# Three of eight conditioning rows through TensorE, the modulation split over VectorE and ScalarE, transposes in five banks

## The chip, the cores and the metric

The kernel runs on one core of one Trainium2 chip. The metric is the device time of one execution in microseconds (us). A core has TensorE (PE in the profile; its weight loads are PEld), VectorE (DVE), ScalarE (ACT), GpSimd (POOL) and SyncE (SP, which here only issues transfers). All times in the text are us from the start of the profiled span, unless they are durations.

## The reference

One layer of a decoder trunk, on 512 tokens of 1024 channels, in float32. The part around the change is the adaLN conditioning and the first modulated norm:

```python
c_act = jax.nn.silu(c)                                   # (1, 1024)
mod = c_act @ w_ada[0] + b_ada[0]                        # (1, 6*1024)
sh1, sc1, g1, sh2, sc2, g2 = jnp.split(mod, 6, axis=-1)
h = rmsnorm(x, norm1_g) * (1.0 + sc1) + sh1
proj = h @ w_in                                          # 1024 -> 2048
...   # gated conv and causal pooling, w_out, residual with g1
...   # second modulated norm (sh2, sc2), router, top-2 of 16 experts, residual with g2
return rmsnorm(x, final_g)
```

`w_ada` is 1024 by 6144. Each of its six column blocks j of 1024 (j = 0 is `sh1`, j = 1 is `sc1`) is needed as a sum over 1024 rows, weighted by `c_act`. Blocks 0 and 1 are needed before the first projection can start.

## The kernel before, in words

**Conditioning.** A block j of `w_ada` lies in SBUF as eight chunks k of 128 rows by 1024 columns (128 partitions, 1024 elements each). `ada(j, k)` on VectorE (line 808) does `acc[:, j % 2] += chunk_k * c_act[:, k]`, one instruction on 128x1024; each waits for the one before it (`ada_ok`) and for the transfer of its chunk (`ada1_in[...]`). `c_act[:, k]` holds one factor for each partition. After eight of them every partition holds a partial sum. `row_sums(j)` on TensorE (lines 1296 to 1305) adds up the 128 partitions: for each k a matmul with 128 columns of `acc` as the stationary operand and a column of ones as the moving one, which puts channel k*128+p into partition p of `bank[7]`. In float32 each such matmul is two instructions in the trace. Chunks 4 to 7 of block 0 lie in ring slot 1, chunk k at `ring_k[1][:, k - 4, :]`; their transfers are `ada1_in[2]` (chunks 4 and 5) and `ada1_in[3]` (6 and 7). Block 1 follows with `ada1_in[4]` to `ada1_in[9]`.

With `ADA_POOL_FROM = 8` VectorE does all 16 instructions of blocks 0 and 1; the code in which GpSimd takes some of them is there and issues none.

**x.** ScalarE scales the rows of x by the inverse root (`xn_rows`, line 554). TensorE transposes them, 8 channel blocks k by 4 token blocks, 32 instructions (line 1290), into seven PSUM banks in turn; ScalarE copies each full bank to `yT[:, k]` (line 558).

**Order on TensorE.** It is written out by hand and TensorE runs it in order: transposes, `row_sums(0)` (`ada_ok` 8), then four matmuls of 128x512 whose result nobody reads (line 1314, into `bank[5]`, each waiting for one more `ada_ok`), then `row_sums(1)` (`ada_ok` 16), then the projection. VectorE reads the sums into `mod1` (lines 830, 831).

**Modulation and split.** `modulate(k)` makes `yT[:, k] = yT[:, k] * mod1[1] + mod1[0]` in place: k = 0, 1, 2, 4 on VectorE (line 842), 3 and 5 on ScalarE (line 571), 6 and 7 on GpSimd (line 449). Each operand of a matmul is split in a rounded high part and a low remainder: ScalarE makes the high part of the moving operand (`norm_high`, line 576), VectorE the low one (`norm_low`, line 838, signal `rhs_low`); for the stationary operand ScalarE makes the high part (`split_half`, line 566, `lhs_high`) and GpSimd the low one (line 456, `lhs_low`), half a tile (four k) at a time.

**Projection.** 16 tiles n of 128 output channels; each is 8 k by 3 matmuls on 128x512 (line 1343). Tile 0 waits at each k for `rhs_low` and at k = 0 and 4 for `lhs_low`. After it come the later tiles, the output projection, the router and the 16 experts, each waiting for what the one before it made.

**GpSimd's order.** Constants, the modulation of k = 6 and 7, `bias_row(2)` (waits for `acc_used` 1, the end of `row_sums(0)`; clears `acc[:, 0]` and fetches a row of biases), and then its `lhs_low` parts.

**Transfers.** SP issues x, blocks 0 and 1 of `w_ada`, then `w_in` by column groups v, C, h, B, the router, and later blocks. `B` goes to ring slot 1 and waits until block 0's chunks there have been used.

Of the kernel before, what the change touches and what calls it, by code (L numbers as in the profile page):

```python
# [19 lines left out]
def hybrid_block(nc, x, c, w_in, conv_w, pool_w, pool_scale, w_out, norm1_g, norm2_g,  # L20
# [21 lines left out]
    with ctx:  # L42
# [3 lines left out]
        def sem(name):  # L46
# [81 lines left out]
        low_k = [ring_low[:, s, :].rearrange("p (k n) -> p k n", k=4) for s in range(6)]  # L128
        ring_w = [ring[:, s, :].rearrange("p (k n) -> p k n", k=KD) for s in range(6)]
# [11 lines left out]
        pool_early = sem("pool_early")  # L141
# [39 lines left out]
        last_stored, low_rows, all_rows, fin_stat, fin_sq, fin_root, res_ok, out_in = (  # L181
            sem(n) for n in ("last_stored", "low_rows", "all_rows", "fin_stat", "fin_sq", "fin_root", "res_ok", "out_in"))
# [23 lines left out]
        ADA_POOL_FROM = 8  # L206
        EARLY = ADA_POOL_FROM + KD
        pool_acc = ring_k[1][:, ADA_POOL_FROM - 4, :] if ADA_POOL_FROM < KD else None
        POOL_SUMS = max(2 * (KD - ADA_POOL_FROM) - 1, 0)
        MOD_ACT, MOD_POOL = (3, 5), (6, 7)  # L210
# [6 lines left out]
        def channel_full(k):  # L217

            if k in MOD_ACT:
                return hT_act, MOD_ACT.index(k) + 1  # L220
            if k in MOD_POOL:
                return pool_early, POOL_SUMS + MOD_POOL.index(k) + 1
            return hT_full, k + 1 - sum(a < k for a in MOD_ACT)
# [54 lines left out]
        def _(sp):  # L278
# [122 lines left out]
        def _(pool):  # L401
# [35 lines left out]
            for k in range(ADA_POOL_FROM, KD):  # L437
                if k == ADA_POOL_FROM:
                    pool.wait_ge(cact_ok, 1)
                pool.wait_ge(ada1_in[k // 2], 16)  # L440
                row = ring_k[1][:, k - 4, :]
                nc.gpsimd.tensor_scalar(row, row, c_act[:, k:k + 1], None, ALU.mult).then_inc(pool_early, 1)
                if k > ADA_POOL_FROM:
                    pool.wait_ge(pool_early, 2 * (k - ADA_POOL_FROM))
                    nc.gpsimd.tensor_tensor(pool_acc, pool_acc, row, ALU.add).then_inc(pool_early, 1)
            pool.wait_ge(mod1_ok, 2)
            for k in MOD_POOL:
# [1113 lines left out]
```

## Time and profile before

| | us |
|---|---|
| median of 3 runs | 558.0 (557.53 to 558.38) |
| the profiled execution, its own time | 557.8 |
| its span | 556.2 |
| busy in the span: PE, DVE, ACT, POOL | 468.2, 469.7, 312.5, 129.3 |
| first instruction of the projection on TensorE | 43.01 |

The profile is of one execution. A busy engine is one that runs an instruction; a wait is put down to the releaser that came last. Where several engines take turns, the share of busy time says little, and the question is which wait ends last at a given place. The span leaves 1.6 us of the execution's time outside.

### The profile page before, as it was taken

The numbers are of one execution on the slowest core, as the hardware profiler recorded it, in microseconds if no ns is written. First come the engines' busy times: TensorE is split into PE (matmuls) and PEld (weight loads), VectorE is DVE, ScalarE is ACT, GpSimd is POOL, SyncE is SP. The second block draws the span as 40 slices with busy tenths as digits, with TensorE's granted clock in tenths as the row PEclk, the third lists the DMA queues.
The fourth block names the chain that finished last, engine by engine and source line by source line (L and its number), as shares of the span: only waits on it lengthen the run. The fifth ranks groups of instructions, "written<-read, shape, count | busy, mean of one in ns | idle before, by whom it ended". The sixth has DMA issues, their size and how long they took to land.

```text
span 556.2 us, 6420 instructions
## 1 busy us (share of the span) xinstructions
PE 468.2 (84%) x2259; PEld 376.4 (68%) x2259; DVE 469.7 (84%) x481; ACT 312.5 (56%) x408; POOL 129.3 (23%) x123
## 2 busy tenths in 40 slices
PE   0369999999899982789999999999999999999600
PEld 0337777777677761577788888888888888888400
DVE  1986579997778787869999999999999999998756
ACT  5534332222426354467687878778787778776102
POOL 3025345665354312001010102101020010000240
PEclk9987999999999997689999999999999999999855
DMA  8999814846945534296999999999999999934384
GB/s 319 411 382 379 325 62 151 300 166 254 385 169 199 229 121 181 79 340 241 365 370 399 410 408 412 410 413 412 413 410 412 413 412 412 410 122 176 109 293 165
DMA packets 47542, 167.40 MB, mean 301 GB/s; under 512 B 3584, under 2 KB 4128, under 8 KB 47520
## 3 DMA queue, kind: packets, MB, share of 16 engines
q1 hardware_dynamic: 40928, 144.00, 67.2%
q0 software_dynamic: 6384, 22.57, 10.6%
q10 hardware_dynamic: 208, 0.54, 0.3%
q8 instruction: 13, 0.21, 0.1%
q14 instruction: 9, 0.07, 0.0%
HBM read 154.52 MB, written 12.58 MB: 300 GB/s over the span
## 4 chain that ended last, share of the span: by engine, by line
PE 70%; DVE 15%; issue 4%; DMA 3%; POOL 3%; ACT 2%; POOLq 0%; SPq 0%; DVEq 0%; ACTq 0%
PE bank L1429 45%; PE bank L1343 13%; PE bank L1385 5%; DVE acc L808 4%; PE bank L1419 3%; POOL low L456 2%; DVE ring_low L913 2%; DMA ring<-in_w_ada_dram 2%; DVE low L919 1%; PE bank L1368 1%; DVE yT L1064 1%; PE bank L1452 1%; DMA ring<-y_rows,slot_main 1%; PE bank L1330 1%; DVE ring L1263 1%
## 5 line engine op out<-in xcount | busy, mean ns | idle before, releaser
L1429 PE MATMUL bank<-ring_low,high 128*128 128x512 f32 x384 | 121.0, 395 | 0.0
L913 DVE TENSOR_TENSOR ring_low<-ring,low 128x2048 fp32r<-128x2048 f32 x48 | 108.1, 2281 | 1.2 <-ACT low L659 1.2
L913 DVE TENSOR_TENSOR ring_low<-ring,high 128x2048 fp32r<-128x2048 f32 x48 | 108.2, 2281 | 0.0
L659 ACT ACTIVATE high<-ring 128x1024 fp32r<-128x1024 f32 x96 | 97.2, 1056 | 10.1 <-PE bank L1429 9.9
L659 ACT ACTIVATE low<-ring 128x1024 fp32r<-128x1024 f32 x96 | 96.9, 1056 | 6.2 <-PE bank L1429 6.1
L1429 PEld LDWEIGHTS bank<-ring_low,high 128*128 128x128 f32 x384 | 73.4, 191 | 16.0
L808 DVE SCALAR_TENSOR_TENSOR acc<-ring,c_act,acc 128x1024 f32<-128x1024 f32 x48 | 73.3, 1527 | 8.1 <-DMA ring<-in_w_ada_dram 4.3
L1429 PE MATMUL bank<-high 128*128 128x512 f32 x192 | 62.5, 407 | 5.5 <-issue 2.8
L1429 PE MATMUL bank<-low,high 128*128 128x512 f32 x192 | 62.1, 401 | 3.8 <-DVE low L1164 3.1
L1343 PE MATMUL bank<-high 128*128 128x512 f32 x128 | 54.2, 424 | 7.2 <-POOL low L456 7.2
L1429 PE MATMUL bank<-low 128*128 128x512 f32 x192 | 60.3, 392 | 0.0
L1429 PE MATMUL bank<-high,low 128*128 128x512 f32 x192 | 60.1, 395 | 0.0
L456 POOL TENSOR_TENSOR low<-ring,high 128x512 fp32r<-128x512 f32 x32 | 49.6, 1551 | 43.0 <-ACT high L566 43.0
L566 ACT ACTIVATE high<-ring 128x512 fp32r<-128x512 f32 x32 | 20.2, 631 | 65.7 <-PE bank L1343 62.4
L1343 PE MATMUL bank<-high,low 128*128 128x512 f32 x128 | 50.6, 396 | 0.0
L1343 PE MATMUL bank<-low,high 128*128 128x512 f32 x128 | 50.6, 395 | 0.0
L1429 PEld LDWEIGHTS bank<-high 128*128 128x128 f32 x192 | 35.7, 193 | 13.0 <-issue 4.2
L1429 PEld LDWEIGHTS bank<-low,high 128*128 128x128 f32 x192 | 35.3, 190 | 10.8 <-DVE acc L1128 3.3
L1429 PEld LDWEIGHTS bank<-high,low 128*128 128x128 f32 x192 | 36.6, 191 | 8.1
L1429 PEld LDWEIGHTS bank<-low 128*128 128x128 f32 x192 | 36.3, 189 | 8.0
L476 POOL DMA_DIRECT2D y_rows<-acc x15 | 8.5, 570 | 137.0 <-DVE acc L1128 137.0
L1343 PEld LDWEIGHTS bank<-high 128*128 128x128 f32 x128 | 24.5, 192 | 15.6 <-POOL low L456 6.8
(191 smaller groups left out, 664.2 us busy)
## 6 DMA issues: line engine op xcount, KB each, us to landing
ring<-in_w_gate_up_dram SPq DMA_DIRECT2D x32, 2048.0 KB, 12.0
ring<-in_w_down_dram SPq DMA_DIRECT2D x16, 2048.0 KB, 12.4
ring<-in_w_ada_dram SPq DMA_DIRECT2D x8, 2048.0 KB, 10.7
ring<-in_w_in_dram SPq DMA_DIRECT2D x8, 1024.0 KB, 16.1
y_rows<-acc POOLq DMA_DIRECT2D x15, 512.0 KB, 7.0
ring<-in_w_ada_dram SPq DMA_DIRECT2D x6, 1024.0 KB, 14.0
ring<-in_w_out_dram SPq DMA_DIRECT2D x2, 2048.0 KB, 8.0
x_sb<-in_x_dram SPq DMA_DIRECT2D x4, 512.0 KB, 5.0
```

The lines of the kernel that those rows point to most:

```text
L456: nc.gpsimd.tensor_tensor(wsplit[1][:, b % 2], lhs_half(b), as_f32(wsplit[0][:, b % 2]), ALU.subtract).then_inc(lhs_low, 1)
L476: pool.dma_start(y_dram[e * P:(e + 1) * P, :], y_sb[e % 2]).then_inc(stored[e % 2], 16)
L566: nc.scalar.activation(wsplit[0][:, b % 2], lhs_half(b), ACT.Copy).then_inc(lhs_high, 1)
L659: nc.scalar.activation(to, ring_k[slot_of(kind, e, odd, k // 4)][:, k % 4, :], ACT.Copy).then_inc(piece_high, 1)
L808: V.scalar_tensor_tensor(out=acc[:, j % 2, :], in0=ring_k[ADA_SLOTS[j][k // 4]][:, k % 4, :], scalar=c_act[:, k:k + 1], in1=acc[:, j % 2, ...
L913: V.tensor_tensor(two(low_k[slot][:, k:k + 2, :]), two(ring_k[slot][:, k:k + 2, :]), as_f32(pair_high[at]), ALU.subtract).then_inc(pair_lo ...
L919: V.tensor_tensor(hT[1][:, i, :], wout_half(h, i), as_f32(hT[0][:, i, :]), ALU.subtract).then_inc(rhs_low, 1)
L1064: ins = V.tensor_tensor(onehot[:, :, e:e + 2, :], q.unsqueeze(3).to_broadcast([P, NT, 2, P]), iota_1[:].unsqueeze(1).unsqueeze(1).to_broad ...
L1343: last = mm(bank[n % 4][:], wsplit[w][:, b % 2, k % 4, :], hT[h][:, k, :], start=k == 0 and q == 0, stop=k == KD - 1 and q == 2)
L1385: last = mm(bank[n % 4][:], wsplit[r][:, b % 2, i % 4, :], hT[w][:, i, :], start=i == 0 and q == 0, stop=i == KD - 1 and q == 2)
L1419: last = nc.tensor.transpose(bank[5 + k // 4][:, (k % 4) * P:(k % 4 + 1) * P], xg[i][:, k * P:(k + 1) * P], ident[:])
L1429: last = mm(bank[to + h][:], left[a][:, k, :], w[:, h * HALF:(h + 1) * HALF], start=k == 0 and q == 0, stop=k == (KD if kind == GU else KF ...
```

## The change

1. `ADA_ROW_FROM = 5`. VectorE sums chunks 0 to 4 of block 0 (five instructions in place of eight) and all eight of block 1. Chunks 5, 6 and 7 go to TensorE: for each, two matmuls with the stationary operand `c_act[:, k:k+1]` (128 rows, one column) and 512 columns of the chunk as the moving one, accumulated in one row of `bank[5]` and `bank[6]`. They stand ahead of the transposes in TensorE's order.
2. ScalarE copies that row (two copies of 1x512) to `row_sb`, one partition of `mixbuf`, after its copies of `yT` (`row_ok`).
3. `row_sums(0)` waits for `row_ok` and `ada_ok` 5 and gets a second matmul for each k: the stationary operand is 128 columns of the one-partition row, the moving one a single one. The four matmuls whose result is not read wait for `ada_ok` 9 to 12 now and `row_sums(1)` for 13.
4. The transposes use five banks in turn, since `bank[5]` and `bank[6]` hold the row; from k = 5 on each waits for ScalarE's copy of the bank.
5. GpSimd modulates nothing: k = 7 goes to ScalarE, k = 6 to VectorE.
6. In the last stage, `combine_rows`, the adds of the low rows are ordered by VectorE's own chain of waits in place of a semaphore of their own.

```diff
-        ADA_POOL_FROM = 8
-        EARLY = ADA_POOL_FROM + KD
-        MOD_ACT, MOD_POOL = (3, 5), (6, 7)
+        ADA_ROW_FROM = 5
+        EARLY = ADA_ROW_FROM + KD
+        MOD_ACT = (3, 5, 7)
+        XT_BANKS = 5
...
                 if m == "B":
-                    sp.wait_ge(ada_ok, ADA_POOL_FROM)
-                    if ADA_POOL_FROM < KD:
-                        sp.wait_ge(acc_used, 1)
+                    sp.wait_ge(ada_ok, ADA_ROW_FROM)
+                    if ADA_ROW_FROM < KD:
+                        sp.wait_ge(row_pe, 1)
...
-            pool.wait_ge(mod1_ok, 2)
-            for k in MOD_POOL:
-                pool.wait_ge(xT_ok, k + 1)
-                nc.gpsimd.tensor_scalar(yT[:, k, :], yT[:, k, :], mod1[:, 1, k:k + 1], mod1[:, 0, k:k + 1],
-                                        ALU.mult, ALU.add).then_inc(pool_early, 1)
...
-                nc.scalar.activation(yT[:, k, :], bank[k % (KD - 1)][:], ACT.Copy).then_inc(xT_ok, 1)
+                nc.scalar.activation(yT[:, k, :], bank[k % XT_BANKS][:], ACT.Copy).then_inc(xT_ok, 1)
+            if ADA_ROW_FROM < KD:
+                act.wait_ge(row_pe, 1)
+                for h in range(2):
+                    nc.scalar.activation(row_sb[:, h * HALF:(h + 1) * HALF], bank[5 + h][0:1, :], ACT.Copy).then_inc(row_ok, 1)
...
             modulate(5)
             norm_high(3)
             split_half(1)
-            for k in range(4, KD):
+            norm_high(4)
+            modulate(7)
+            for k in range(5, KD):
                 norm_high(k)
...
             modulate(4)
-            for k in range(3, KD):
+            norm_low(3)
+            modulate(6)
+            for k in range(4, KD):
                 norm_low(k)
...
+            pe.wait_ge(cact_ok, 1)
+            for k in range(ADA_ROW_FROM, KD):
+                pe.wait_ge(ada1_in[k // 2], 16)
+                for h in range(2):
+                    last = mm(bank[5 + h][0:1, :], c_act[:, k:k + 1], ring_k[1][:, k - 4, h * HALF:(h + 1) * HALF],
+                              start=k == ADA_ROW_FROM, stop=k == KD - 1)
+            if ADA_ROW_FROM < KD:
+                last.then_inc(row_pe, 1)
...
             for k in range(KD):
-                if k == KD - 1:
-                    pe.wait_ge(xT_ok, 1)
+                if k >= XT_BANKS:
+                    pe.wait_ge(xT_ok, k + 1 - XT_BANKS)
...
                     last = mm(to, acc[:, j, cols], ones[:, 0:1], start=True, stop=not two)
                     if two:
-                        last = mm(to, pool_acc[:, cols], ones[:, 0:1], start=False, stop=True)
+                        last = mm(to, row_sb[:, cols], ones[0:1, 0:1], start=False, stop=True)
...
-            pe.wait_ge(ada_ok, ADA_POOL_FROM)
-            if ADA_POOL_FROM < KD:
-                pe.wait_ge(pool_early, POOL_SUMS)
+            pe.wait_ge(ada_ok, ADA_ROW_FROM)
+            if ADA_ROW_FROM < KD:
+                pe.wait_ge(row_ok, 2)
             row_sums(0)
             pe.wait_ge(xT_ok, KD)
             for k in range(KD - 4, KD):
-                pe.wait_ge(ada_ok, ADA_POOL_FROM + k)
+                pe.wait_ge(ada_ok, ADA_ROW_FROM + k)
                 mm(bank[5][:], ident[:], gate_bc[:, 0:HALF], start=True, stop=True)
```

TensorE's rows before, from its start to tile 0 of the projection. `work` is the first of the scaled x tiles, `ident` the identity; L1290 are the transposes, L1302 `row_sums`, L1314 the matmuls that nobody reads. One row stands here for one float32 matmul, which is two instructions in the trace (a transpose is one).

```order
L1282 MATMUL bank7<-ident,prm 128x32 [waits prm_in,const_ok]
L1290 MATMUL bank0<-ident,work 128x128 [waits prmT_ok,xn_ok]
...
L1290 MATMUL bank0<-ident,work 128x128 [waits xT_ok]
...
L1302 MATMUL bank7<-ones,acc 128x1 [waits ada_ok,cact_ok,const_ok]
L1302 MATMUL bank7<-ones,acc 128x1 x7
L1314 MATMUL bank5<-gate_bc,ident 128x512 [waits ada_ok,xT_ok]
L1314 MATMUL bank5<-gate_bc,ident 128x512 [waits ada_ok] x3
L1302 MATMUL bank7<-ones,acc 128x1 [waits ada_ok]
```

The same place in the changed kernel: L1279 are the one-row matmuls on chunks 5, 6 and 7, L1289 the transposes, L1300 and L1302 the two matmuls of each k of `row_sums(0)` (`mixbuf` is `row_sb`), L1312 the matmuls that nobody reads.

```order
L1273 MATMUL bank7<-ident,prm 128x32 [waits prm_in,const_ok]
L1279 MATMUL bank5<-ring,c_act 1x512 [waits ada1_in2,cact_ok]
L1279 MATMUL bank6<-ring,c_act 1x512
L1279 MATMUL bank5<-ring,c_act 1x512 [waits ada1_in3]
...
L1289 MATMUL bank0<-ident,work 128x128 [waits prmT_ok,xn_ok]
...
L1300 MATMUL bank7<-ones,acc 128x1 [waits row_ok,ada_ok,const_ok]
L1302 MATMUL bank7<-ones,mixbuf 128x1
...
L1312 MATMUL bank5<-gate_bc,ident 128x512 [waits ada_ok,xT_ok]
L1312 MATMUL bank5<-gate_bc,ident 128x512 [waits ada_ok] x3
L1300 MATMUL bank7<-ones,acc 128x1 [waits ada_ok]
```

Six matmuls moved in ahead of the transposes, eight into `row_sums(0)`, and that now waits for `row_ok` of ScalarE.

ScalarE's rows before, from the last copy of a transposed bank on: L566 is `split_half`, L576 `norm_high`, L571 `modulate`.

```order
L558 ACTIVATE yT<-bank0 128x512 [waits xT_pe]
L566 ACTIVATE high<-ring 128x512 [waits win_in00]
L576 ACTIVATE high<-yT 128x512 [waits hT_full] x2
L571 ACTIVATE yT<-yT,mod1 128x512 [waits xT_ok,mod1_ok]
...
L566 ACTIVATE high<-ring 128x512 [waits win_in01]
L576 ACTIVATE high<-yT 128x512 [waits hT_full]
L576 ACTIVATE high<-yT 128x512 [waits hT_act]
L576 ACTIVATE high<-yT 128x512 [waits pool_early] x2
```

And in the changed kernel (L546 are the copies of the row, L554 `split_half`, L564 `norm_high`, L559 `modulate`):

```order
L542 ACTIVATE yT<-bank2 128x512 [waits xT_pe]
L546 ACTIVATE mixbuf<-bank5 1x512 [waits row_pe]
L546 ACTIVATE mixbuf<-bank6 1x512
L554 ACTIVATE high<-ring 128x512 [waits win_in00]
...
L554 ACTIVATE high<-ring 128x512 [waits win_in01]
L564 ACTIVATE high<-yT 128x512 [waits hT_full]
L559 ACTIVATE yT<-yT,mod1 128x512 [waits xT_ok,mod1_ok]
L564 ACTIVATE high<-yT 128x512 [waits hT_act]
```

The two copies of the row stand behind all eight copies of `yT`, and one more modulation stands between the high parts of k = 4 and k = 5.

## Rows read from the trace of the kernel before

**Rows 1.** The page: its first line.
```profile
span 556.2 us, 6420 instructions
```

**Rows 2.** The chain that ended last, 0 to 110: start, us, what.
```profile
35.09 1.96 PE bank L1302 x16
37.42 2.49 POOL yT L449 x2
41.68 1.29 POOL low L456
43.01 13.23 PE bank L1343 x48
```

**Rows 3.** Timeline of DVE: start, us, instruction, count, idle time before it.
```profile
18.48 16.56 DVE L808 SCALAR_TENSOR_TENSOR acc<-ring,c_act,acc 128x1024 f32<-128x1024 f32 x12
38.65 0.69 DVE L838 TENSOR_TENSOR low<-yT,high 128x512 fp32r<-128x512 f32 x1
39.26 1.81 DVE L842 TENSOR_SCALAR yT<-yT,mod 128x512 f32<-128x512 f32 x1
41.84 1.67 DVE L838 TENSOR_TENSOR low<-yT,high 128x512 fp32r<-128x512 f32 x1 [0.17 <-ACT high L576]
43.89 4.18 DVE L838 TENSOR_TENSOR low<-yT,high 128x512 fp32r<-128x512 f32 x5
```

**Rows 4.** Issues of w_ada in 4:5, then in 5:6: first and last start, time to landing.
```profile
L282 SPq DMA_DIRECT2D ring<-in_w_ada_dram x2: 485/520/556, 3.9 to 4.5; - x2
DMA to landing us min/median/max: 13.0/14.0/15.1
L282 SPq DMA_DIRECT2D ring<-in_w_ada_dram x3: 556/871/2769, 4.5 to 6.0; - x3
DMA to landing us min/median/max: 15.1/17.2/18.9
```

**Rows 5.** Timeline of PE up to the first projection tiles.
```profile
22.91 0.48 PE L1290 MATMUL bank<-ident,work 128*128 128x128 f32 x1 [15.52 <-ACT shift_bc L554]
...
26.59 0.42 PE L1290 MATMUL bank<-ident,gate_bc 128*128 128x128 f32 x1
...
26.99 0.27 PE L1290 MATMUL bank<-ident,shift_bc 128*128 128x128 f32 x1
...
28.41 1.84 PE L1302 MATMUL bank<-ones,acc 128*128 128x1 f32 x16
30.11 1.96 PE L1314 MATMUL bank<-gate_bc,ident 128*128 128x512 f32 x4
33.70 1.12 PE L1314 MATMUL bank<-gate_bc,ident 128*128 128x512 f32 x2 [0.26 <-DVE acc L808]
50.41 0.39 PE L1343 MATMUL bank<-high,low 128*128 128x512 f32 x1
```

**Rows 6.** Timeline of ACT.
```profile
24.06 0.60 ACT L558 ACTIVATE yT<-bank 128x512 f32<-128x512 f32 x1 [1.21 <-PE bank L1290]
26.62 2.74 ACT L558 ACTIVATE yT<-bank 128x512 f32<-128x512 f32 x5 [0.26 <-PE bank L1290]
32.73 0.63 ACT L566 ACTIVATE high<-ring 128x512 fp32r<-128x512 f32 x1 [3.36 <-DMA ring<-in_w_in_dram]
```

**Rows 7.** By stretch: busy of PE, PEld, DVE, ACT, POOL, granted clock, DMA, GB/s.
```profile
37.00:38.00 1.00, 0.03 (x1) 0.00 (x0) 0.89 (x4) 0.08 (x1) 0.58 (x1) 0.59 1.05 387
47.20:47.60 0.40, 0.40 (x3) 0.30 (x2) 0.40 (x2) 0.00 (x0) 0.00 (x0) 0.72 1.04 384
214.40:214.80 0.40, 0.21 (x8) 0.22 (x9) 0.13 (x1) 0.15 (x1) 0.00 (x0) 0.85 0.00 0
521.80:522.20 0.40, 0.40 (x3) 0.28 (x2) 0.37 (x2) 0.00 (x0) 0.00 (x0) 0.90 0.00 0
```

**Rows 8.** Timeline of PE around two later changes of clock.
```profile
208.20 1.98 PE L1330 MATMUL bank<-acc,ones 128*128 128x512 f32 x4
518.75 0.76 PE L1429 MATMUL bank<-low,high 128*128 128x512 f32 x1 [3.08 <-DVE low L1164]
```

More of the change, by code:

```diff
@@ L140, in hybrid_block @@
         ada1_in = [sem(f"ada1_in{i}") for i in range(10)]
-        pool_early = sem("pool_early")
+        row_pe, row_ok = sem("row_pe"), sem("row_ok")
         x_in = [sem(f"x_in{t}") for t in range(NT)]
@@ L180, in hybrid_block @@
         o_gathered, o_stored, o_order, o_seen = (sem("over_" + n) for n in ("gathered", "stored", "order", "seen"))
-        last_stored, low_rows, all_rows, fin_stat, fin_sq, fin_root, res_ok, out_in = (
-            sem(n) for n in ("last_stored", "low_rows", "all_rows", "fin_stat", "fin_sq", "fin_root", "res_ok", "out_in"))
+        last_stored, all_rows, fin_stat, fin_sq, fin_root, res_ok, out_in = (
+            sem(n) for n in ("last_stored", "all_rows", "fin_stat", "fin_sq", "fin_root", "res_ok", "out_in"))
         again = sem("again")
@@ L205, in hybrid_block @@
         ADA_FROM, ADA_PER = 5, 3
-        ADA_POOL_FROM = 8
-        EARLY = ADA_POOL_FROM + KD
-        pool_acc = ring_k[1][:, ADA_POOL_FROM - 4, :] if ADA_POOL_FROM < KD else None
-        POOL_SUMS = max(2 * (KD - ADA_POOL_FROM) - 1, 0)
-        MOD_ACT, MOD_POOL = (3, 5), (6, 7)
+        ADA_ROW_FROM = 5
+        EARLY = ADA_ROW_FROM + KD
+        pool_acc = ring_k[1][:, ADA_ROW_FROM - 4, :] if ADA_ROW_FROM < KD else None
+        MOD_ACT = (3, 5, 7)
+        XT_BANKS = 5
         BEFORE_MIX = 24
@@ L800, in ada @@
                 if j:
-                    n -= KD - ADA_POOL_FROM
+                    n -= KD - ADA_ROW_FROM
                 if n == 0:
@@ L821, in _ @@
             inverse_root(slice(0, NT), rstd_ok)
-            for k in range(4, ADA_POOL_FROM):
+            for k in range(4, ADA_ROW_FROM):
                 ada(0, k)
-            if ADA_POOL_FROM < KD:
-                ada(1, 0)
-            for k in range(0 if ADA_POOL_FROM == KD else 1, KD):
+            for k in range(KD):
                 ada(1, k)
@@ L1245, in combine_rows @@
                 dve.wait_ge((low_in, high_in)[i][t], 16)
+                ins = V.scalar_tensor_tensor(out=x_sb[:, t, :], in0=(y_low, y_high)[i][t], scalar=combine[:, i, t:t + 1],
+                                             in1=x_sb[:, t, :], op0=ALU.mult, op1=ALU.add)
                 if i:
-                    dve.wait_ge(low_rows, t + 1)
-                V.scalar_tensor_tensor(out=x_sb[:, t, :], in0=(y_low, y_high)[i][t], scalar=combine[:, i, t:t + 1],
-                                       in1=x_sb[:, t, :], op0=ALU.mult,
-                                       op1=ALU.add).then_inc((low_rows, all_rows)[i], 1)
+                    ins.then_inc(all_rows, 1)
+                else:
+                    link(ins)
             def final_stat(pair):
@@ L1286, in _ @@
             for k in range(KD):
-                if k == KD - 1:
-                    pe.wait_ge(xT_ok, 1)
+                if k >= XT_BANKS:
+                    pe.wait_ge(xT_ok, k + 1 - XT_BANKS)
                 for t in range(NT):
-                    last = nc.tensor.transpose(bank[k % (KD - 1)][:, t * P:(t + 1) * P],
+                    last = nc.tensor.transpose(bank[k % XT_BANKS][:, t * P:(t + 1) * P],
                                                xn_rows[t][:, k * P:(k + 1) * P], ident[:])
@@ L1294, in _ @@
             pe.wait_ge(const_ok, 2)
-            pe.wait_ge(cact_ok, 1)
             def row_sums(j):
-                two = j == 0 and ADA_POOL_FROM < KD
+                two = j == 0 and ADA_ROW_FROM < KD
                 for k in range(KD):
```

15 lines of the change are left out of this document (2 added, 13 removed).

## Prediction

> **What bounds the kernel now.** I read the page first: it gives the span, 556.2 us [rows 1]; the execution itself took 557.8 and the median of the runs is 558.0, so a change found in the trace is added to 557.8, and 0.2 more to set it against the median. Then the chain that ended last, for the stretch of the change. There TensorE's second `row_sums` ends at 37.05 (35.09 and 1.96), GpSimd modulates k = 6 and 7 until 39.91 (37.42 and 2.49), clears a buffer, makes its first `lhs_low` from 41.68 to 42.97, and TensorE starts the projection at 43.01 and is then on the chain without a gap [rows 2]. The reader should see that the first tile waits for GpSimd, and GpSimd for `row_sums(1)`. The timelines of VectorE, TensorE and ScalarE then say what `row_sums(1)` waits for: 12 sums in 16.56 us, 1.38 each with what lies between them, the last ending at 35.04 [rows 3], 0.05 ahead of `row_sums(1)`. TensorE had done the rest in VectorE's shade. After tile 0 (its last matmul starts at 50.41 [rows 5], so it ends near 50.8 at the latest; I take 50.6, since the next tile's matmuls follow inside its 0.39) everything is a chain through TensorE, so what moves the end of tile 0 moves the end of the program by as much. That is the quantity I work out.
>
> **VectorE's part.** Three sums fewer are 3 x 1.38 = 4.1 us, so the last sum could end at 30.9. Block 1 can't start before its first chunk has landed: of the three issues at 4.5, 5.06 (4.5 and 0.556) and 6.0 the second lands after 17.2, at 22.2 [rows 4]. Eight sums from there end at 22.25 + 11.1 = 33.3. So VectorE gives back 1.7 us, not 4.1, if nothing else takes its place.
>
> **TensorE's part, in its own order.** Half and full pace first. The first transpose starts at 22.91 and the 18th at 26.59, 0.216 apart; the 20th at 26.99 and `row_sums(0)`, which follows the 32nd, at 28.41, 0.109 apart [rows 5]. The pitch halves, so TensorE is at half speed (1.2 GHz) up to 26.8 and at full (2.4 GHz) behind it. `row_sums` at full speed: 16 instructions from 28.41 to 30.11, 0.106 each; at half I take the transposes' ratio, 0.21. A 128x512 instruction of line 1314 at full speed: four in 1.96 of which the last lasts 0.56, so 0.47 each; at half 0.91 (the same ratio) [rows 5].
>
> - *The one-row matmuls.* The trace has no matmul with one stationary column. Nearest is line 1314, also float32 with 512 moving columns: 0.47 or 0.91 an instruction. From below: the transposes' 0.11. I take line 1314, since the moving columns are the same. `ada1_in[2]` lands at 3.9 + 13.0 = 16.9 and `ada1_in[3]` at 4.5 + 15.1 = 19.6 [rows 4], so 12 instructions start at 17.0, in an engine that has been idle. The clock rose 3.9 us after TensorE's start at 22.9, 4.4 after that at 43.01 (0.72 granted in the stretch to 47.6, so near 47.4), and 3.1 after that at 518.75 (0.90 in the stretch from 521.8) [rows 2, 5, 7, 8]; I take 3.7. Up to 20.7 four instructions, the other eight at 0.47: end at 24.4. `xn_ok` came at 22.9, so the transposes start 1.5 us later than now but at full speed: 32 x 0.11 = 3.5, end at 27.9 (28.4 before).
> - *ScalarE's copies.* The first came 1.15 after the first transpose at half speed [rows 5, 6]; three pitches and 0.5; at full speed that is 0.8, so 25.2. Eight at 0.55 (2.74 / 5) [rows 6] end at 29.6; 0.55 a copy is slower than 0.44 a bank, but TensorE's bank waits are for copies five banks back, which are made by then. Then the two copies of the row. 1x512 is not in the trace. The lower bound is nothing, the upper one the 0.55 of 128x512, and I take that, since the elements read one after the other in a partition are as many. They end at 30.7. `split_half(0)` waits for `w_in` until 32.73 [rows 6] and covers them.
> - *`row_sums(0)`* can therefore start at 30.7 and not at 28.4, and it has 32 instructions. At full speed this is 3.4 us.
> - *The clock.* It falls when TensorE has had little to do: at 37.2 (0.59 granted over 37 to 38), 2.4 us after the last 128x512 instruction ended at 34.82, though `row_sums(1)` ran between; and near 214.7 (0.85 over 214.4 to 214.8), 4.5 after the matmuls that end at 210.18 [rows 5, 7, 8]. So `row_sums` did not hold the clock. Now TensorE's last dense work ends at 27.9, followed by an idle 2.8 us and then by `row_sums(0)`: the clock falls between 30.3 and 32.4, middle 31.35. Six instructions at 0.106, 26 at 0.21 (5.5): end at 36.8. Ahead of the change there was no such gap (28.41 follows the transposes at once).
> - *The four unread matmuls* (8 instructions) no longer wait for anybody: VectorE's sums 9 to 12 are done by 32. Their cover, VectorE's 1.38 a sum, is gone, and they stand in TensorE's way: 3.7 us at half speed (four), the rest at 0.47: 36.8 + 3.7 + 1.9 = 42.4.
> - *`row_sums(1)`*: 1.96 [rows 2], end 44.3. VectorE has been waiting since 33.3.
>
> So `row_sums(1)` ends 7.3 us later than now.
>
> **What the modulation gives back.** Between the end of `row_sums(1)` (37.05) and the end of tile 0 (50.64) lie 13.6 us now. GpSimd's part, 5.9 us from 37.05 to 42.97 [rows 2], goes off the path: its `bias_row(2)` needs only `row_sums(0)` and its first `lhs_low` is ready long before. Tile 0 can start when VectorE and ScalarE have made k = 0, some 2.3 after `row_sums(1)`. What then limits it is VectorE's way to the low part of k = 7. Now it goes from 37.3 to 48.07 (43.89 and 4.18) [rows 3], 10.8 us. One modulation is added, at most 0.69, the time of a low part that nothing disturbs. Beside GpSimd's two modulations and its two low parts VectorE took 1.81 and 1.67 for such an instruction, 1.1 and 1.0 more [rows 3]; one of the two remains, beside GpSimd's second `lhs_low`, so 1.1 goes. And VectorE no longer waits for high parts that wait for GpSimd, some 0.7 of the 4.18 that five take (five at 0.69 are 3.45). That leaves 9.7 of the 10.8, 0.3 for `mod1` ahead of it and 0.7 behind it for the last three matmuls: the end of tile 0 comes 10.7 us behind `row_sums(1)` in place of 13.6. So 2.9 us come back; bounds 2.0 (the clock rises late in tile 0) and 3.9 (no contention).
>
> **Edits at nothing.** The SP queue waits for `row_pe` ahead of `B`, but it has waited ahead of `h` for the end of the transposes already, which follow the one-row matmuls on TensorE; those end at 27.9 and not 28.4, so no transfer is later. `ada_ok` 5 and 9 come early too. In the last stage the four ordered adds of the low rows stand ahead of adds that wait for the transfer of the high rows, which hides a wait of a tenth each; without that cover it would be under half a us. The projection's later tiles, GpSimd's `lhs_low` and VectorE's pooling sums all follow tile 0 and move with it.
>
> **Sum.** 557.8 + 7.3 - 2.9 = 562.2, and against the median 562.4; I say 562.2. With the fall of the clock at 30.3 it is 0.6 more, at 32.4 one less; with the clock's rise at 3.1 or 4.3 after a start, 0.3 either way twice; with the bounds of the modulation 0.9 more or 1.0 less. This case's own range is 560 to 564.5.
>
> **The Trainium skill against a row.** The nearest row for the price of a load from one partition is `row_sums` with 128 partitions, 0.106 an instruction. The Trainium skill ("TensorE: Matmul & The Clock Gate", LDWEIGHTS) says the load goes with the number of columns and not with the rows; by that the eight added matmuls cost what the first eight do, as in the sum, and rival C's 1.7 us would not exist. The same page (PE-mode transpose) says that transposes don't bring TensorE's clock up; by it the fall would be counted from 24.4. The trace disagrees: the pitch went from 0.21 to 0.11 in the middle of transposes alone [rows 5].
>
> **Rivals.**
> - *A, the sum above, slower: 562.2.* Chance 0.60.
> - *B, the clock holds.* `row_sums(0)`, dense and twice as long as one that ran with gaps around it, keeps the clock up. Then 30.7 + 3.4 + 3.8 + 2.0 = 39.9, 2.9 later, less 2.9: 557.8, the same. For it: between 28.41 and 30.11 it did not fall. Against: the fall at 37.2 behind `row_sums(1)`. Chance 0.18, a quarter of it faster by over 0.2%, from the bound of 3.9.
> - *C, faster: loads from one partition cost next to nothing* and, the stretch being short, the clock holds too: 1.7 less than B, 556.1. It decides when `row_sums(0)` and the unread matmuls together take less than 7.3 us from 30.7 (`row_sums(1)` ending below 39.95). Nothing in the trace has one partition. Chance 0.10.
> - *D, the one-row matmuls don't raise the clock*; no row shows what such a matmul does to it. Then 12 x 0.91 = 10.9 from 17.0, transposes from 27.9 and first at half speed to 33.2, copies to 35.3, `row_sums(0)` to 40.9, unread matmuls 46.4, end 48.4: 11.3 less 2.9, 566.2. Chance 0.08.
> - *E, transposes don't count for the clock*: the fall comes near 27.7, all of `row_sums(0)` runs at half speed, 6.8 in place of 6.1, 562.9. It is the rule of the page named above. Chance 0.04, since the rows speak against it.
>
> **Numbers.** 0.2% is 1.1 us, about what a measurement of this kernel can tell from no change. Slower: A, D, E, 0.70 after A's lower edge is taken off; same: most of B and that edge, 0.15; faster: C and part of B, 0.15. The range 556.8 to 564.8 leaves out C, D and the tails of A.
>
> **What the profile of the changed kernel would show.** One-row matmuls from 17.0, with a pitch that halves near 20.7; transposes from about 24.4 at 0.11; VectorE's last early sum ending at 33.3; `row_sums(0)` starting at 30.7 with a pitch of 0.21 for most of it and a granted clock of 0.5 near 32 to 40; the unread matmuls behind it with no wait; `row_sums(1)` ending near 44; tile 0 ending near 55. I would be wrong if the clock reads 1.00 through 31 to 39, if line 1302's instructions are much closer than line 1300's, or if the one-row matmuls take less than 0.4 an instruction at full speed.

## The result, and the profile after

The changed kernel takes 564.99 us (median of 4 runs, 564.28 to 565.14), the kernel before beside it 557.76: ratio 1.0127, 95% interval 1.0114 to 1.0139. It is 7.2 us slower. The forecast was 562.2 with a range up to 564.8: the direction and the chain of waits up to `row_sums(1)` were as forecast, the time lies 0.2 above the range. The profiled execution took 564.98; its page begins with this line, which answers to [rows 1].

```profile
span 563.4 us, 6474 instructions
```

The chain that ended last, for the start of the program (start, us, what), answers to [rows 2]. It no longer passes through VectorE's sums or GpSimd. It goes from the landing of chunk pair 2 through the one-row matmuls (L1279), ScalarE's copies of `yT` and of the row (L542, L546), `row_sums(0)` (L1300 and L1302 in turn), the unread matmuls (L1312), and `row_sums(1)`.

```profile
3.89 14.02 DMA ring<-in_w_ada_dram
17.91 0.14 issue
18.05 7.51 PE bank L1279 x12
25.56 0.60 PE bank L1289 x4
26.19 4.03 ACT yT L542 x8
30.21 0.86 ACT mixbuf L546 x2
31.08 0.14 issue
31.21 0.35 PE bank L1300 x2
...
38.45 5.91 PE bank L1312 x8
44.35 1.69 PE bank L1300 x16
46.15 0.17 DVE mod L819
```

TensorE's timeline answers to [rows 5] (start, us, instruction, count, idle time before it and what ended it).

```profile
18.05 7.51 PE L1279 MATMUL bank<-ring,c_act 128*1 128x512 f32 x12 [10.59 <-DMA ring<-in_w_ada_dram]
25.49 0.33 PE L1289 MATMUL bank<-ident,work 128*128 128x128 f32 x1
...
28.94 0.27 PE L1289 MATMUL bank<-ident,shift_bc 128*128 128x128 f32 x1
31.21 0.35 PE L1300 MATMUL bank<-ones,acc 128*128 128x1 f32 x2 [2.00 <-ACT mixbuf L546]
31.50 0.38 PE L1302 MATMUL bank<-ones,mixbuf 1*128 1x1 f32 x2
31.80 0.38 PE L1300 MATMUL bank<-ones,acc 128*128 128x1 f32 x2
...
33.76 0.58 PE L1302 MATMUL bank<-ones,mixbuf 1*128 1x1 f32 x2
34.27 0.59 PE L1300 MATMUL bank<-ones,acc 128*128 128x1 f32 x2
...
38.38 5.98 PE L1312 MATMUL bank<-gate_bc,ident 128*128 128x512 f32 x8
44.19 1.84 PE L1300 MATMUL bank<-ones,acc 128*128 128x1 f32 x16
48.49 0.77 PE L1341 MATMUL bank<-high 128*128 128x512 f32 x1 [2.46 <-DVE low L826]
```

The reader should see three things. The pause of 2.00 ahead of 31.21 is the wait for ScalarE: it copies the row from 30.21 on, behind its eight copies of `yT`. `row_sums(0)` lasts from 31.21 to 38.38, 7.17 us, where it took 1.70 before. Inside it the step from one pair to the next goes from 0.30 (31.50 to 31.80) to 0.51 (33.76 to 34.27), for two instructions: the clock has fallen. The granted clock says when (stretch, TensorE's busy share, granted clock, DMA share, GB/s); 0.50 is the level of 1.2 GHz:

```profile
31.00:32.00 1.00, 0.79 (x6) 1.00 1.04 383
32.00:33.00 1.00, 1.00 (x8) 0.88 1.05 387
33.00:34.00 1.00, 1.00 (x6) 0.50 1.05 387
...
42.00:43.00 1.00, 1.00 (x3) 0.50 1.04 385
43.00:44.00 1.00, 1.00 (x4) 1.00 1.06 385
```

It fell at 32.8 and rose at 43.0, 4.6 us after the unread matmuls had begun. VectorE's timeline answers to [rows 3]: its early sums end at 34.06 (23.05 and 11.01), and it then has nothing to do for 12.01 us until `row_sums(1)` has ended.

```profile
23.05 11.01 DVE L798 SCALAR_TENSOR_TENSOR acc<-ring,c_act,acc 128x1024 f32<-128x1024 f32 x8 [2.35 <-DMA ring<-in_w_ada_dram]
46.07 0.17 DVE L818 COPY mod<-bank 128x8 f32<-128x8 f32 x1 [12.01 <-PE bank L1300]
...
50.80 0.69 DVE L826 TENSOR_TENSOR low<-yT,high 128x512 fp32r<-128x512 f32 x1
51.41 2.40 DVE L830 TENSOR_SCALAR yT<-yT,mod 128x512 f32<-128x512 f32 x1
53.74 2.48 DVE L826 TENSOR_TENSOR low<-yT,high 128x512 fp32r<-128x512 f32 x4
```

`row_sums(1)` ends at 46.03 and not at 37.04 [rows 2]: 9.0 us later. From its end to the first matmul of line 1322 (line 1324 before), which follows tile 1, it is 17.01 us in place of 19.04: the modulation gives back 2.0. 9.0 - 2.0 is 7.0, the span grew by 7.2, and every later distance is the same as before to a few tenths.

### The profile page after: what moved, and what is told of

It is laid out like the page before. It is cut to its first block, busy times and chain, and to the rows that moved or that the text cites. A ratio compares the mean times of both kernels' runs of the same rounds, so it can differ in the third digit from the quotient of the medians.

```text
span 563.4 us, 6474 instructions
## 1 busy us (share of the span) xinstructions
PE 482.2 (86%) x2287; PEld 382.9 (68%) x2287; DVE 464.6 (82%) x479; ACT 313.5 (56%) x411; POOL 125.4 (22%) x121
## 3 DMA queue, kind: packets, MB, share of 16 engines
q0 software_dynamic: 6384, 22.57, 10.5%
## 4 chain that ended last, share of the span: by engine, by line
PE 72%; DVE 12%; DMA 4%; issue 4%; ACT 4%; POOL 2%; SPq 0%; POOLq 0%; DVEq 0%; ACTq 0%
PE bank L1427 45%; PE bank L1341 12%; PE bank L1383 4%; PE bank L1417 3%; DMA ring<-in_w_ada_dram 2%; DVE ring_low L903 2%; POOL low L440 2%; PE bank L1279 1%; DVE low L909 1%; PE bank L1312 1%; PE bank L1366 1%; DVE yT L1054 1%; PE bank L1450 1%; DMA ring<-y_rows,slot_main 1%; PE bank L1300 1%
## 5 line engine op out<-in xcount | busy, mean ns | idle before, releaser
L798 DVE SCALAR_TENSOR_TENSOR acc<-ring,c_act,acc 128x1024 f32<-128x1024 f32 x45 | 69.5, 1543 | 10.9 <-DMA ring<-in_w_ada_dram 7.5
L554 ACT ACTIVATE high<-ring 128x512 fp32r<-128x512 f32 x32 | 20.2, 631 | 63.0 <-PE bank L1341 60.6
```

The source lines that it names most:

```text
L554: nc.scalar.activation(wsplit[0][:, b % 2], lhs_half(b), ACT.Copy).then_inc(lhs_high, 1)
L798: V.scalar_tensor_tensor(out=acc[:, j % 2, :], in0=ring_k[ADA_SLOTS[j][k // 4]][:, k % 4, :], scalar=c_act[:, k:k + 1], in1=acc[:, j % 2, ...
```

## The experiments

Each edit is against the changed kernel. Two milestones are read from each profile: the end of `row_sums(1)` (S1), and from there to the matmul behind tile 1 (D). S1 varies with the landings of the first transfers: in these profiles the one-row matmuls began between 17.1 and 18.1. The ratio is to the median of the kernel before, run beside it on the same chip. Theory S in the expectations is the account of the prediction: TensorE's way from the one-row matmuls to `row_sums(1)` sets the time, and what is taken out of it comes back.

| kernel | us | ratio to before (95%) | S1 | D |
|---|---|---|---|---|
| before, profile | 557.8 | | 37.04 | 19.04 |
| changed | 564.99 | 1.0127 (1.0114 to 1.0139) | 46.03 | 17.01 |
| no_unread | 560.39 | 1.0043 (1.0027 to 1.0059) | 40.85 | 16.95 |
| unread_first | 559.84 | 1.0035 (1.0023 to 1.0048) | 40.52 | 16.95 |
| split_only | 556.88 | 0.9987 (0.9974 to 1.0001) | 38.91 | 16.95 |
| rows_only | 566.25 | 1.0152 (1.0129 to 1.0176) | 45.64 | 19.15 |
| row_copy_first | 560.88 | 1.0057 (1.0042 to 1.0072) | 41.49 | 17.00 |
| no_second | 559.38 | 1.0023 (1.0007 to 1.0040) | 40.09 | 16.96 |
| before_again | 559.57, one | | 37.78 | 19.80 |
| split_early | 557.41 | 0.9984 (0.9972 to 0.9997) | 39.07 | 16.82 |
| split_early_warm | 557.25 | 0.9986 (0.9973 to 0.9999) | 38.89 | 16.82 |
| direct7 | 555.77 | 0.9960 (0.9945 to 0.9975) | 36.46 | 17.24 |
| direct67 | 557.88 | 0.9988 (0.9973 to 1.0004) | 40.36 | 16.79 |
| row_apart | 564.61 | 1.0133 (1.0101 to 1.0165) | 43.71 | 17.28 |

### no_unread: the four unread matmuls taken out

```diff
-            for k in range(KD - 4, KD):
-                pe.wait_ge(ada_ok, ADA_ROW_FROM + k)
-                mm(bank[5][:], ident[:], gate_bc[:, 0:HALF], start=True, stop=True)
```

> The changed kernel without the four matmuls of 128x512 that nobody reads, between row_sums(0) and row_sums(1). Theory S (one chain in TensorE's order: one-row matmuls, transposes, ScalarE's copies, row_sums(0) at a falling clock, unread matmuls, row_sums(1)): the 5.8 us of the unread matmuls go, but row_sums(1) then runs at half speed, 3.4 us in place of 1.7, so 4.1 us come back: 560.9. Rival U (the unread matmuls are plain added time): 5.8 come back, 559.2. Rival T (the w_ada chunks landed later in the changed kernel, and that delays everything): row_sums(1) is not earlier, 565.

560.39, 4.6 less than the changed kernel. `row_sums(1)` now runs at half speed and the sum is still shorter:

```profile
37.27 3.58 PE L1300 MATMUL bank<-ones,acc 128*128 128x1 f32 x16
```

So those matmuls, free in VectorE's shade before, stand on the path now.

### unread_first: the same matmuls ahead of `row_sums(0)`, where they fill the wait for the row

```diff
+            pe.wait_ge(xT_ok, XT_BANKS)
+            for k in range(4):
+                mm(bank[4][:], ident[:], gate_bc[:, 0:HALF], start=True, stop=True)
             pe.wait_ge(ada_ok, ADA_ROW_FROM)
...
-            for k in range(KD - 4, KD):
-                pe.wait_ge(ada_ok, ADA_ROW_FROM + k)
-                mm(bank[5][:], ident[:], gate_bc[:, 0:HALF], start=True, stop=True)
```

> The changed kernel with the four unread matmuls moved into the gap between the transposes and row_sums(0) (they write another bank). Theory S: they take 3.8 us at full speed, of which 2.1 lie in the gap; the clock falls later, inside row_sums(0) or row_sums(1): row_sums(1) ends between 39.6 (clock held) and 43, so 558.6 to 562. Rival T: 565.

559.84, 5.2 less. In TensorE's timeline the eight instructions take 3.60 at full speed, and `row_sums(0)` starts behind them without a pause and keeps full speed until 33.8:

```profile
27.41 3.60 PE L1307 MATMUL bank<-gate_bc,ident 128*128 128x512 f32 x8
30.85 0.28 PE L1300 MATMUL bank<-ones,acc 128*128 128x1 f32 x2
...
36.94 3.58 PE L1300 MATMUL bank<-ones,acc 128*128 128x1 f32 x16
```

Nothing was left out: moving four matmuls is worth 5.2 us.

### split_only: the modulation's new places without the rows; rows_only: the rows without them

```diff
-        ADA_ROW_FROM = 5
+        ADA_ROW_FROM = 8
```

> The changed kernel with ADA_ROW_FROM = 8: all 16 sums on VectorE, no row and no copy of it; the new split of the modulation and the five banks stay. Theory S: the rows cost 9.0 us up to the end of row_sums(1) and the new split gives back 2.3 behind it, so this one takes 557.8 - 2.3 = 555.5. Rival M (the new split gains nothing, since VectorE's sixth modulation beside GpSimd takes 2.4 us): 557.8 or more.

```diff
-        MOD_ACT = (3, 5, 7)
+        MOD_ACT, MOD_POOL = (3, 5), (6, 7)
...
+            for k in MOD_POOL:
+                pool.wait_ge(xT_ok, k + 1)
+                nc.gpsimd.tensor_scalar(yT[:, k, :], yT[:, k, :], mod1[:, 1, k:k + 1], mod1[:, 0, k:k + 1],
+                                        ALU.mult, ALU.add).then_inc(row_ok, 1)
```

> The changed kernel with the modulation split as it was before (k = 6 and 7 on GpSimd, 3 and 5 on ScalarE); rows on TensorE as changed. Theory S: 557.8 + 9.0 = 566.8, since row_sums(1) still ends near 46 and the first tile then waits for GpSimd as before. Rival M: no slower than the changed kernel, 565 or less.

The rows alone cost 8.3 us, and D stays at 19.15. The split alone shortens D to 16.95, 2.1 less, but its time is only 1.1 less, where 2.3 had been expected, and its interval (0.9974 to 1.0001) just reaches no change. The two, 8.3 and -1.1, add up to the 7.2 of the whole change. Of the 1.0 that is missing the trace shows 0.8: GpSimd, which waits for nothing now, makes its first `lhs_low` beside VectorE's last early sum, and that sum takes 2.11 in place of 1.29. The chain of waits has the sum, the timeline of GpSimd the low part and TensorE's timeline the wait behind it:

```profile
34.80 2.11 DVE acc L798
```
```profile
34.30 1.52 POOL L440 TENSOR_TENSOR low<-ring,high 128x512 fp32r<-128x512 f32 x1 [0.41 <-ACT high L554]
```
```profile
36.96 1.95 PE L1300 MATMUL bank<-ones,acc 128*128 128x1 f32 x16 [1.08 <-DVE acc L798]
```

That the overlap is the cause is read from the traces: the last sum takes 2.11 in all three kernels in which all early sums are on VectorE and GpSimd is free, and in direct7, where it has begun before GpSimd's part starts (34.04), the eleven sums keep 1.38 each. No run took GpSimd's low part away.

### row_copy_first: the copies of the row ahead of those of `yT`

```diff
-            for k in range(KD):
-                act.wait_ge(xT_pe, k + 1)
-                nc.scalar.activation(yT[:, k, :], ...)
             if ADA_ROW_FROM < KD:
...
+            for k in range(KD):
+                act.wait_ge(xT_pe, k + 1)
+                nc.scalar.activation(yT[:, k, :], ...)
```

> The changed kernel with ScalarE's two copies of the row ahead of its eight copies of the transposed banks. row_sums(0) can then follow the transposes near 29.1 without the gap of 2.1 us. Theory S: the clock falls 2.4 to 4.5 us behind the transposes, so later in row_sums(0): it ends near 35, the unread matmuls near 41, row_sums(1) near 42.7, 3.3 earlier: 561.7. If dense row_sums(0) holds the clock until the unread matmuls start, row_sums(1) ends near 39.7: 558.7. Rival G (the gap doesn't matter, only the number of matmuls does): 2.1 earlier at most, 562.9.

560.88, 4.1 less. `row_sums(0)` starts at 28.20, behind the transposes, with no pause. The clock fell all the same (0.59 granted over 31 to 32), 3.0 us after the transposes, where it was 3.7 in the changed kernel: `row_sums` alone doesn't hold it.

### no_second: `row_sums(0)` without its second matmuls

```diff
-                two = j == 0 and ADA_ROW_FROM < KD
+                two = False
```

> The changed kernel without the second matmul of each k in row_sums(0), so the three rows are missing from the sum (the shift of the first modulation is incomplete); everything that makes the row stays. Theory S: row_sums(0) takes 1.7 us in place of 7.2 and ends at 32.9 just as the clock falls; unread matmuls to 38.5, row_sums(1) to 40.3, 5.7 earlier: 559.3; with no fall of the clock 7.5 earlier, 557.5. Rival K (loads from one partition cost next to nothing, the 7.2 us come from the clock alone): row_sums(0) still takes 5 us or more, 562 or more.

559.38, 5.6 less, as expected. This kernel leaves the three rows out of the shift.

```profile
29.61 2.95 PE L1300 MATMUL bank<-ones,acc 128*128 128x1 f32 x16 [2.00 <-ACT mixbuf L546]
32.42 5.99 PE L1312 MATMUL bank<-gate_bc,ident 128*128 128x512 f32 x8
```

### before_again: the kernel before, a second profile

> The kernel before, profiled once more. In the first profile the second pair of w_ada chunks of block 0 landed at 16.9, and in five later ones TensorE's or VectorE's work on it starts 0.2 to 1.1 us later. Theory J (the landing varies by a us from run to run): row_sums(1) ends between 37.0 and 38.9 here. Rival T (the changed order of work delays the landings): it ends at 37.0 again, within 0.1.

`row_sums(1)` ended at 37.78 and not at 37.04, so the landings vary without any change, as theory J has it. D was 19.80 and not 19.04. The clock rose 6.0 us after tile 0 had started at 43.75, where [rows 7] have about 4.4. The rise after a start of transposes or of matmuls with 512 moving columns, which I had taken as 3.1 to 4.4, is thus about 3 to 6 over all profiles; the difference between two profiles of one kernel is up to 1 us at each such place.

### split_early and split_early_warm: what is next in tile 0

Both have `ADA_ROW_FROM = 8` and `XT_BANKS = 7`, and `split_half(1)` moved up, so that GpSimd's second `lhs_low` runs before the modulation:

```diff
             split_half(0)
+            split_half(1)
             norm_high(0)
...
             norm_high(3)
-            split_half(1)
```

> All 16 sums on VectorE, seven banks, the new split of the modulation, and ScalarE makes the high part of the second half tile right behind the first, before mod1, so that GpSimd's second low part is made before VectorE's modulations. Theory C (in the changed kernel VectorE's modulation of k = 6 takes 2.4 us because GpSimd works beside it, and tile 0 waits 0.6 to 0.9 us for it): tile 0 ends about 1 us earlier than in split_only, 556.9 - 1.0 = 555.9. Rival N (GpSimd beside it costs nothing, it is the queue of VectorE that is full): 556.9.

VectorE's `modulate(6)` is back at 0.54, but D is 16.82, a tenth less than in split_only, and the time 557.41: of the 1.0 expected nothing came. The second kernel also puts two matmuls behind `row_sums(1)`, to keep the clock up:

```diff
             row_sums(1)
+            for k in range(2):
+                mm(bank[5][:], ident[:], gate_bc[:, 0:HALF], start=True, stop=True)
```

> As split_early, with two more unread matmuls of 128x512 behind row_sums(1), in the 2.5 us in which TensorE waits for the first low part. Theory H (the clock falls in that gap, and tile 0 starts at half speed): the clock holds or falls later, tile 0 ends when VectorE has made k = 7, 0.5 us earlier or less: 555.4. Rival: tile 0 is bound by VectorE's parts alone, or they delay it: 555.9 or more.

TensorE then ran tile 0 at full speed from its start, and waited for low parts instead:

```profile
41.78 0.47 PE L1343 MATMUL bank<-high 128*128 128x512 f32 x1 [1.07 <-DVE low L826]
```

D is the same 16.82 and the time, 557.25, too, where 555.4 had been expected: here the clock does not set the end of tile 0. But the kernels don't show VectorE undisturbed. The collision with GpSimd has only moved, to VectorE's last three low parts. VectorE's timeline of split_early, and then GpSimd's:

```profile
46.61 2.99 DVE L826 TENSOR_TENSOR low<-yT,high 128x512 fp32r<-128x512 f32 x3 [0.59 <-ACT high L564]
```
```profile
47.73 1.32 POOL L440 TENSOR_TENSOR low<-ring,high 128x512 fp32r<-128x512 f32 x1 [6.83 <-ACT high L554]
```

Three low parts take 2.99 beside GpSimd's `lhs_low` of a later tile, and 1.90 in direct67, where GpSimd is idle at that time. The first of them waits 0.59 for ScalarE, and the first two modulations take 1.43 beside GpSimd's clearing of a buffer, against 1.00 in split_only. So VectorE is done 10.5 us after `row_sums(1)` (49.60), later than the 10.2 of split_only, and TensorE waits for it. In direct67 VectorE is done after 9.0 us; there TensorE, at half speed until 49.4, no longer waits for it, and D is 16.79. What tile 0 would gain with neither the collision nor the low clock, no run shows.

### direct7 and direct67: rows of chunks as the stationary operand

Chunk 7 alone (direct7), or 6 and 7 (direct67), is multiplied with `c_act` as the moving operand, ahead of the transposes. The result is in the shape of `row_sums`, so no copy of a row and no second matmul are needed; VectorE adds it. `split_half(1)` is early as above.

```diff
-        ADA_ROW_FROM = 5
+        ADA_ROW_FROM = 7
...
-            V.tensor_copy(mod1[:, 0, :], bank[7][:, 0:KD]).then_inc(mod1_ok, 1)
+            link(V.tensor_copy(mod1[:, 1, :], bank[7][:, 2 * KD:3 * KD]))
+            V.tensor_tensor(mod1[:, 0, :], bank[7][:, 0:KD], mod1[:, 1, :], ALU.add).then_inc(mod1_ok, 1)
...
+            pe.wait_ge(ada1_in[3], 16)
+            for k in range(KD):
+                last = mm(bank[7][:, 2 * KD + k:2 * KD + k + 1], ring_k[1][:, 3, k * P:(k + 1) * P], c_act[:, 7:8], start=True, stop=True)
```

> As split_early, but chunk 7 of block 0 goes to TensorE another way: eight matmuls with 128 columns of the chunk as the stationary operand and c_act as the moving column, ahead of the transposes, which give the sums by channel at once; no row, no copy, no second matmul in row_sums(0), one small copy and add on VectorE more. Theory S (what makes the rows dear is what they add between ScalarE's copies and row_sums(1), not that TensorE sums): VectorE's last early sum ends 1.4 us earlier, the 16 instructions take 3.4 us of idle time from 19.6, and 1.0 us comes back: 554.9. Rival W (the transposes then start later, at half speed, and eat it): 556 or more.

555.77, ratio 0.9960: faster than both kernels. TensorE's timeline:

```profile
20.47 3.54 PE L1276 MATMUL bank<-c_act,ring 128*128 128x1 f32 x16 [13.08 <-DMA ring<-in_w_ada_dram]
...
29.00 1.84 PE L1295 MATMUL bank<-ones,acc 128*128 128x1 f32 x16
30.70 3.68 PE L1303 MATMUL bank<-gate_bc,ident 128*128 128x512 f32 x8
34.51 1.95 PE L1295 MATMUL bank<-ones,acc 128*128 128x1 f32 x16
```

The time had been expected at 554.9. There is one sum less on VectorE, and TensorE just keeps up: its `row_sums(1)` starts 0.06 after VectorE's last sum (34.45). Against split_early VectorE's last sum ends 2.4 us earlier: 1.4 of it is the sum, 0.8 is that the last one no longer waits for GpSimd (2.11 there), and 0.2 an earlier start. So the gain is not that of the moved chunk alone.

> As direct7, with chunks 6 and 7 of block 0 on TensorE (32 instructions with a moving column of one in the idle time before the transposes), so VectorE does 14 sums. VectorE gains at most 0.9 us more, since block 1's first chunk lands near 23. The 32 instructions take 6.8 us at half speed from about 20.3 and push the transposes from 23.9 to 27.1. If that still fits (row_sums(0) by 34, the unread matmuls then stand in the way for 1 to 2 us) it takes as long as direct7, 555.8; I expect 556.5, between direct7 and the kernel before. Rival (only VectorE's count matters): 554.9.

557.88, a miss: I had expected 556.5. The second chunk costs another 3.4 us ahead of the transposes, and what follows has no shade left; TensorE's chain is the bound again, with S1 at 40.36 and not 36.46:

```profile
20.52 6.96 PE L1277 MATMUL bank<-c_act,ring 128*128 128x1 f32 x32 [13.13 <-DMA ring<-in_w_ada_dram]
...
31.85 0.42 PE L1286 MATMUL bank<-ident,gate_bc 128*128 128x128 f32 x1
...
32.42 0.27 PE L1286 MATMUL bank<-ident,work 128*128 128x128 f32 x1
```

The clock adds 0.8. TensorE was busy from 20.52 on, but its 32 one-column instructions ran 0.214 apart throughout, and the transposes behind them (from 27.34) stayed at 0.21 until 32.3: they took 5.96 us, in direct7 5.12.

### row_apart: the two kinds of matmul of `row_sums(0)` one kind after the other

The second kind gets columns of its own, and VectorE adds the two sums.

```diff
...
-                    if two:
-                        last = mm(to, row_sb[:, cols], ones[0:1, 0:1], start=False, stop=True)
+                if two:
+                    for k in range(KD):
+                        to, cols = bank[7][:, 2 * KD + k:2 * KD + k + 1], slice(k * P, (k + 1) * P)
+                        last = mm(to, row_sb[:, cols], ones[0:1, 0:1], start=True, stop=True)
```

> The changed kernel with the eight matmuls on the one-partition row behind the eight on acc, in columns of their own, in place of alternating with them; VectorE adds the two sums (one small instruction more). In the changed kernel all 32 instructions of row_sums(0) are 0.155 apart at full speed and 0.257 at half, where those of row_sums(1) are 0.106. Theory A (alternating operands of 128 partitions and of one is what costs): both halves run at 0.106 or 0.21, row_sums(0) takes 5.1 us in place of 7.2, 2.0 us come back less 0.2: 563.2. Rival O (a load from one partition is dear by itself): the second half runs at 0.2 or 0.3, and less than 1 us comes back: 564 or more.

```profile
29.73 2.83 PE L1302 MATMUL bank<-ones,acc 128*128 128x1 f32 x16 [2.01 <-ACT mixbuf L546]
32.49 3.57 PE L1306 MATMUL bank<-ones,mixbuf 1*128 1x1 f32 x16
35.98 6.05 PE L1316 MATMUL bank<-gate_bc,ident 128*128 128x512 f32 x8
```

At half speed an instruction with a stationary operand of one partition takes 0.218 (32.49 to 35.98, 16 of them), one of 128 partitions 0.214 (in no_unread four take 1.01 and sixteen 3.58), and alternating, two of one kind and two of the other, 0.257 (0.52 and 0.51 in turn for two instructions in the changed kernel's chain). So alternation costs 0.04 to 0.05 an instruction, and a load from one partition is as dear as from 128. In the changed kernel the second matmul of each k also adds to the result of the first, and row_apart takes that away too. But direct67 adds in the same way with 128 partitions alone, and its instructions are 0.214 apart (6.96 less 3.54 for 16 more): the adding is free. The Trainium skill ("TensorE: Matmul & The Clock Gate", LDWEIGHTS) says the load goes with the columns and not with the rows; this agrees. In the profile `row_sums(0)` takes 6.25 in place of 7.17, and not the 5.1 expected, since the clock fell at 30.5; D is 0.3 longer, by VectorE's added copy and sum. The time, 564.61, is no answer: I had expected 563.2, it is 0.4 below the changed kernel and inside the intervals. That alternation makes `row_sums(0)` longer is shown; what of that reaches the end of the program is not.

## Why the prediction was wrong by 2.8 us

The chain of waits up to `row_sums(1)` was the one forecast. The time went wrong in the size of one of its terms, in where it started, and, behind it, in which low part sets the end of tile 0; and with them in the range that I gave the likeliest case (560 to 564.5).

- *VectorE's part*: predicted last sum at 33.3, measured 34.06; off the path, as said.
- *The one-row matmuls*: predicted 7.4 us for twelve, measured 7.44 (18.05 to 25.49). They do raise the clock, so rival D is out: the transposes run at full pitch from 25.49, 0.109 apart.
- *Their start*: 17.0 predicted, 18.05 measured. The pair was issued as before at 3.9 and landed at 17.9, where it had landed at 16.9 [rows 4]. In the other profiles they began at 17.1 to 17.9, so this is the spread of landings and no effect of the change; a single trace had given the start as a point.
- *ScalarE's copies*: predicted end 30.7, measured 31.07 with a start of TensorE 1.1 later: 0.50 a copy, and 0.43 to 0.5 for a row. They are covered for ScalarE by the wait for `w_in`, as said; for TensorE they are the 2.00 of pause.
- *`row_sums(0)`*: **the first step that failed.** Predicted 6.1, measured 7.17. I priced 32 instructions by the pitch of 16 of one kind, 0.106 and 0.21; alternating they take 0.155 and 0.257. No row of before alternates the two, and I had set no upper bound on that. The clock's fall, 31.35 predicted with a bound of 32.4, came at 32.8, 3.7 after the transposes; it made the term smaller, not larger.
- *The unread matmuls*: 5.6 predicted, 5.8 measured; *`row_sums(1)`* 1.9 and 1.84. Together +9.0 in place of +7.3. Of these 1.7 us the start is +1.1, the way from the last one-row matmul to `row_sums(0)` -0.6 (5.7 for 6.3), `row_sums(0)` +1.1, the unread matmuls +0.2. Taking a piece out of this chain gave what was expected, reckoned from the profile of the changed kernel, within 0.8 us: no_unread 4.6 for 4.1, row_copy_first 4.1 for 3.3, no_second 5.6 for 5.7.
- *What the modulation gives back*: **the second step that failed.** 2.9 predicted, 2.0 measured, the bound that I had given. The forecast had tile 0 end 0.7 behind VectorE's low part of k = 7. VectorE got there almost as said, 10.2 us after `row_sums(1)` (53.74 and 2.48) for 10.0, although its meeting with GpSimd cost more than the 1.1 that I took: `modulate(6)` takes 2.40 beside GpSimd's `lhs_low` and the clearing of its buffer behind it, against 0.54 alone, 1.9 more. But `modulate(6)` stands right ahead of the low part of k = 4. TensorE waited for that one and then had 12 instructions of tile 0 left, 2.9 us at full speed, so tile 0 ended 11.4 us after `row_sums(1)` (next tile at 57.42) and not 10.7; the last 0.2 come in tile 1. With `modulate(6)` back at 0.54, split_early gained only 0.1, since there the low part of k = 7 came late, by its own meeting with GpSimd and a wait for ScalarE.

TensorE's timeline where it waits for the low part of k = 4:

```profile
54.55 0.47 PE L1341 MATMUL bank<-high 128*128 128x512 f32 x1 [0.87 <-DVE low L826]
```

GpSimd's timeline for that place:

```profile
51.30 1.34 POOL L440 TENSOR_TENSOR low<-ring,high 128x512 fp32r<-128x512 f32 x1 [9.75 <-ACT high L554]
52.59 0.94 POOL L432 MEMSET acc<- 128x1024 f32 x1
```

GpSimd is done at 53.53, VectorE's instruction, begun at 51.41, at 53.81. The Trainium skill ("SBUF — State Buffer", SBUF: two separate sides) calls the port pair that the two engines share an exclusive lock for some kinds of VectorE instruction: whoever starts first holds it for a whole instruction. The trace agrees that VectorE's instruction, begun second, ends only after GpSimd's: 2.40 is the 2.1 us until GpSimd's two instructions end and 0.3 more, and split_only's sum, 34.80 to 36.91, ends 1.09 after GpSimd's 35.82. Both rests are shorter than the instruction alone (0.54 and 1.29), so the trace does not show that VectorE did nothing at all before.

Of the rivals, B and C are out by the granted clock of 0.50 from 33 to 43, and C also by the pitch of the one-partition rows. E is out, since `row_sums(0)` began at full pitch and the fall came at 32.8, not near 27.7: the transposes count. The 1.7 and the 0.9 make 2.6 of the 2.8; the other 0.2 lie behind tile 1, inside the spread between profiles. The range of the likeliest case let one term at a time go to its bound; here both fell on the same side. About 1 us of the 1.7 is the late landing of this one profile. The median of the four runs equals that profile's time, so whether the landing was late in all of them stays open.

## What to carry to other kernels

Work taken from a busy engine goes to one that was hidden behind it: add up the whole order of the receiving engine, fillers too, and compare it with the time that is freed (here 4.1 us were freed, 1.7 of them usable, and `row_sums(1)` ended 9.0 later). Of such an order the last piece that still fits is worth having (direct7: one chunk, and no copy of a row on ScalarE), and the next one loses it. And price alternating kinds of instruction by a row that alternates, or from above; a row of one kind run on its own is a lower bound. Where one engine waits for another at several places, work out each place and what is left to do behind it: here the end of tile 0 hung on the low part of k = 4, not on the last one.

## What was not expected of the hardware

- Alternating stationary operands of 128 partitions and of one cost 0.155 and 0.257 an instruction at the two clock levels, against 0.106 and 0.214 for 128 alone and 0.218 for one alone.
- The clock rose about 3 to 6 us after a start of transposes or of matmuls with 512 moving columns, and fell 2.0 us (changed kernel, 44.4 to 46.4) to 5.4 us (rows_only, 44.0 to 49.4) after the last of them, so a term that holds a stretch between the two is uncertain by some 1 to 2 us.
- Dense matmuls with one moving column did not stop the fall (row_copy_first), and in direct67 TensorE ran 32 of their instructions at the pitch of half speed for 6.8 us and then needed 5.0 us of transposes before its clock rose.
- VectorE's float32 instructions beside GpSimd: 0.54 became 2.40, 1.29 became 2.11.
